# The choice of rows for three steps ahead, moved in front of the copies of y

**Trace summary.** The page is one execution under the profiler, slowest core; times in us unless marked ns, Lnnn a source line. Parts: engine busy times, 40 slices in busy tenths (PEclk is TensorE's granted clock), DMA queues, the critical chain, the costliest instruction groups (busy, mean ns, idle before and its releaser), DMA issues.

```text
span 1008.8 us, 13835 instructions
## 1 busy us (share of the span) xinstructions
PE 878.6 (87%) x4863; PEld 412.4 (41%) x4863; DVE 347.0 (34%) x1014; ACT 199.5 (20%) x362; POOL 157.8 (16%) x133
## 2 busy tenths in 40 slices
PE   4895999989999999899999999898987897998960
PEld 3474745554554444333333333333333333343420
DVE  2233243553456433433232232222321221332326
ACT  5100010120121122122222222221221121222123
POOL 0000082000000112212122222112211121121120
PEclk9598999989999999899999999999998898999995
DMA  9979422063369698899999999999999999998936
GB/s 333 346 269 273 167 76 85 1 260 112 123 257 349 195 384 318 305 344 365 382 374 376 381 388 386 363 370 344 401 389 373 395 379 358 386 372 312 376 69 254
DMA packets 70236, 302.33 MB, mean 300 GB/s; under 512 B 10020, under 2 KB 15348, under 8 KB 45062
## 3 DMA queue, kind: packets, MB, share of 16 engines
q1 hardware_dynamic: 48184, 206.43, 52.9%
q0 software_dynamic: 14208, 38.40, 15.0%
q10 hardware_dynamic: 7776, 56.63, 13.9%
HBM read 279.52 MB, written 35.22 MB: 312 GB/s over the span
## 4 chain that ended last, share of the span: by engine, by line
PE 47%; DMA 35%; DVE 7%; issue 4%; SPq 2%; ACT 1%; DVEq 1%; another core or an unknown queue 1%; POOLq 0%; ACTq 0%
DMA moe_sums<-arena 29%; PE bank L1141 13%; PE bank L1163 7%; PE bank L1088 6%; PE bank L937 5%; PE bank L915 4%; DMA arena<-in_w_exp_up 4%; PE bank L869 3%; PE bank L853 3%; DMA arena<-in_w_ada 2%; SPq L573 1%; DVE arena L1831 1%; PE bank L1152 1%; PE bank L884 1%; PE bank L1108 1%
## 5 line engine op out<-in xcount | busy, mean ns | idle before, releaser
L1141 PE MATMUL bank<-arena 128*32 128x512 f32 (+2 forms) x1616 | 367.4, 624 | 19.5 <-DMA arena<-in_w_exp_up 19.2
L1141 PEld LDWEIGHTS bank<-arena 128*32 128x32 f32 (+2 forms) x1616 | 121.5, 138 | 222.9 <-issue 219.3
L1163 PE MATMUL bank<-arena 128*32 128x512 f32 (+2 forms) x808 | 174.4, 596 | 4.1 <-ACT arena L1456 2.1
L793 POOL DMA_INDIRECT moe_sums<-arena x44 | 75.5, 1715 | 412.0 <-DVE arena L2030 377.8
L1163 PEld LDWEIGHTS bank<-arena 128*32 128x32 f32 (+2 forms) x808 | 57.7, 133 | 85.5 <-issue 81.2
L1469 ACT ACTIVATE arena<-arena 128x1024 f32<-128x1024 f32 x44 | 54.7, 1243 | 157.8 <-DVE arena L1831 157.6
L1830 DVE TENSOR_TENSOR arena<-bank,arena 128x512 f32<-128x512 f32 x48 | 33.3, 693 | 146.3 <-PE bank L1163 117.6
L1819 DVE TENSOR_TENSOR arena<-arena,bank 128x256 f32<-128x256 f32 x48 | 20.3, 423 | 183.1 <-ACT arena L1450 183.1
L869 PEld LDWEIGHTS bank<-arena 128*128 128x128 f32 (+1 forms) x440 | 55.6, 194 | 48.1 <-issue 34.3
L869 PE MATMUL bank<-arena 128*128 128x128 f32 (+1 forms) x440 | 63.0, 287 | 13.4 <-DVE arena L1584 10.6
L915 PE MATMUL bank<-arena 128*128 128x260 f32 x256 | 60.6, 398 | 1.4 <-DVE arena L1613 1.4
(11 more groups left out here) (254 smaller groups left out, 601.2 us busy)
## 6 DMA issues: line engine op xcount, KB each, us to landing
arena<-in_w_exp_gate SPq DMA_DIRECT2D x64, 1024.0 KB, 12.8
arena<-in_w_exp_up SPq DMA_DIRECT2D x64, 1024.0 KB, 30.5
arena<-in_w_exp_down ACTq DMA_DIRECT2D x54, 1024.0 KB, 11.5
arena<-in_w_ada SPq DMA_DIRECT2D x12, 2048.0 KB, 12.5
arena<-in_w_exp_down SPq DMA_DIRECT2D x10, 1024.0 KB, 17.5
arena<-in_w_in SPq DMA_DIRECT2D x2, 2048.0 KB, 23.2
arena<-in_w_in SPq DMA_DIRECT2D x1, 4096.0 KB, 22.0
moe_sums<-arena POOLq DMA_DIRECT2D x8, 512.0 KB, 5.3
```

What stands on the lines that cost most here:

```text
L793: pool.indirect_dma_start(out=sums, out_offset=bass.IndirectOffsetOnAxis(ap=sidx[:, par:par + 1], axis=0), in_=Y[:, (par + NT) % 2, :], in ...
L1141: ins = mm(out[c:c + m], xT[:, k, c:c + m], gu_w[q][:, :, k, :], start=(k == 0), stop=(k == KD - 1), tile_position=(0, c))
L1163: ins = mm(bank[2 + f][c:c + m, :], aT[:, par, k, c:c + m], dn_w[q][:, k, f * 512:(f + 1) * 512], start=(k == 0), stop=(k == 1), tile_posi ...
```

**Old kernel.**

| what | value |
|---|---|
| time, median of 3 runs | 1011.5 us (1008.86 to 1012.75) |
| the profiled execution's own time | 1010.63 us |
| its span | 1008.8 us |
| busy: PE, PEld, DVE, ACT, POOL | 878.6, 412.4, 347.0, 199.5, 157.8 us |
| the chain that ended last | PE 47%, DMA 35% (of it `moe_sums<-arena` 29% of the span), DVE 7%, issue 4% |
| granted TensorE clock, mean | 0.946 |
| DMA share 345:400, 400:500, 500:600, 600:700 us | 0.90, 0.94, 1.01, 0.99 |
| DMA share 700:800, 800:900, 900:1008 us | 1.02, 0.99, 0.73 |
| DMA bytes, 500:900 us | 151.35 MB, mean 378 GB/s |

**Task.**

```python
_, eidx = lax.top_k(jnp.where(emask, biased, -jnp.inf), TOP_K)     # 8 of 64 experts for each token
...
gates = jnp.einsum('tk,tke->te', wts, jax.nn.one_hot(eidx, N_EXPERTS, dtype=jnp.float32))
hg = jnp.einsum('td,edf->tef', t, w_eg)
hu = jnp.einsum('td,edf->tef', t, w_eu)
a = jax.nn.silu(hg) * hu * gates.astype(t.dtype)[:, :, None]
routed = jnp.einsum('tef,efd->td', a, w_ed)
```

**Change tried.** In the 42 planned steps the choice of rows for step w + 3 is called directly behind the gated product of step w, ahead of the copies of y and of the copy of the scatter's indices; before, it came behind both. In the loop it is called ahead of the copy of the scatter's indices; there it already stood ahead of the copies of y. No instruction is added or taken away.

```diff
@@ -2047,6 +2047,7 @@
                 take_rows(w, par, second)
                 rows_of(w + 2, par)
                 gated(n, P, np_, mgate[:, par:par + 1])
+                choose_packed(w + 3)
                 if first:
                     y_sample()
                 else:
@@ -2055,7 +2056,6 @@
 
             for w in range(N_ST):
                 item(w, w % 2, second_at(w), first=(w == 0))
-                choose_packed(w + 3)
                 if w == LIST_STEP - 1:
                     listed_counts()
                 elif w == LIST_STEP:
@@ -2077,8 +2077,8 @@
                     take_rows(w + j, j, 2)
                     rows_of(w + (j + 2), j)
                     gated(n + j, P, (j + NT) % 2, mgate[:, j:j + 1])
+                    choose_listed(w + (j + 3), 1 - j, i * 4 + (2 + 2 * j))
                     keep_rows(w + j, j)
-                    choose_listed(w + (j + 3), 1 - j, i * 4 + (2 + 2 * j))
                     y_step(w + j, j, w + (j - 1))
                 assert loop[0].n == DVE_STEPS, loop[0].n
```

**Estimate beforehand.** It took TensorE as the limit by busy time, with saturated DMA engines and chained scatters close beside it; 1011.5 - 27.7 + about 24 given back = about 1008 us, 8 times in 10 between 998 and 1014 us.

**Outcome.** The edit saved 0.63% of the run time.

The changed kernel took 1004.35 us (median of 17 runs, 999.07 to 1007.75) against 1010.59 us for the kernel before on the same chips (17 runs, 1008.04 to 1013.84). The ratio is 0.9937 with a 95% interval of 0.9924 to 0.9951: 6.2 us, or 0.63%, faster. The profiled execution has a span of 1002.8 us, 6.0 us shorter than the one before.

The account below looks back on a forecast made before the run.

Parts of the forecast that it names:

- the class given 0.33: Whole kernel: the outcome faster by over 0.5%, given a chance of 0.33.
- All of TensorE's 27.7 us of waits for the choice should go, and y is not delayed: Expert steps: the choice fits into VectorE's 3.18 us idle ahead of y's copy, so 27.7 us of TensorE's waits go.
- About 24 us are given back: Saturated stretch: of 27.7 us, about 24 return as longer waits for weights and y waiting for its buffer.
- the buffers of y: Expert steps: y waits for the scatter that frees its buffer, part of the about 24 us given back.
- The next scatter still waits for the last: Expert steps: chained scatters, 12.5 us to land plus about 1.3 us to the next issue, keep the end from moving by 27.7 us.
- About 2 us ahead of 500 us: Ahead of 500 us, where the DMA engines still have room: about 2 us of removed waits stay as gain.
- 1 to 2 us in the loop at the end: Loop at the end, outside the saturated stretch: 1 to 2 us stay as gain.

Follow-up runs that it names:

- half reloads: Each planned weight reload leaves out 1 MB of 3 MB; against the kernel before, old order 953.73 us (ratio 0.9428), new order 932.65 us (0.9228).

**Why the prediction was right, and what it mis-sized.**

The forecast was a small gain, 1008 us out of 1011.5, because the waits that go would come back behind saturated DMA engines. Measured were 6.2 us less (1004.35 against 1010.59 us, ratio 0.9937). Direction and mechanism held; the forecast gain of 3.5 us was about half of what came. A time within 0.5% had the highest chance (0.55); what came, 0.63% faster, lay just beyond it, in the class given 0.33.

**The main cause.** The change frees TensorE from waiting for the choice of rows, which stood on VectorE behind a copy that waits for a scatter to land. It frees 25.9 us of such waits between 490 and 960 us, and there the DMA engines, busy all the time up to 900 us at 374 to 381 GB/s, give no more: waits for weights rise from 19.2 to 29.0 us and waits for gathered rows from 2.6 to 21.7 us. That the DMA load is what takes the gain back is shown by a run: with a third of each planned weight reload left out, the same change took the kernel from 953.7 to 932.7 us, 21.1 us, and TensorE was then busy without a gap from 490 to 700 us. With the full load the change keeps 6.2 us. In the profiles a lead of 6.7 us (how much sooner a scatter starts than in the kernel before) arises from 380 to 490 us, where the DMA share was 0.92 and rose to 0.96; up to 5.5 us more, won by 711 us, is lost again in a wait for weights. That the early lead is the part that is kept is not shown: with the new order in the first 11 planned steps alone the kernel gained only 1.7 us.

"All of TensorE's 27.7 us of waits for the choice should go, and y is not delayed": right. None is left in the profile, and the choice was done 5.2 us ahead of the copy of y in the step looked at.

"About 24 us are given back": right in kind, but with luck in the sum. In the profiles' sums 27.7 us went and 28.9 us came back as the two waits for DMA, so by them nothing of the 27.7 us stays; the gain lies in rows that the forecast had not counted (below). The forecast named weights and the buffers of y. Weights grew by 9.8 us; the larger part, 19.1 us, came as waits for gathered rows, which it had not named.

"The next scatter still waits for the last": as a reason this was wrong. With each scatter freed from the one before it the new order took 1005.9 us and the old 1010.9 us, no faster than with them in a row. (From a landing to the next issue the traces show 1.0 us, not the forecast's 1.3.) Their 12.5 us go with the load on the DMA engines (10.3 us in the new order with a third of each planned reload left out). The Trainium skill says in "DMA: Bandwidth & Descriptors", section "Issuing engines are not separate DMA queues", that transfers started by different engines run on the same 16 DMA engines and interleave. The traces agree: leaving out part of the weights that SyncE loads shortened GpSimd's scatters, in the new order, from 12.6 to 10.3 us.

"About 2 us ahead of 500 us": this term was too small for what the traces show there; a lead of 6.7 us arose by 490 us (5.4 us with the new order in the first 11 planned steps alone, 6.0 us in the new order with freed scatters). Two things were missed. Only waits put down to the choice's own instruction were counted (1.7 us ahead of 490 us), while 3.7, 1.4 and 0.5 us stood under the names of other instructions, which VectorE runs behind the choice to prepare the loop's list; of these 7.3 us, 2.9 are left. And a wait can cost more than its idle time: after a wait of 1.43 us the next 32 gate and up products took 5.34 us, and 3.65 us where the wait was gone. The two make 4.4 + 1.7 = 6.1 us. How much of such a lead lasts to the end is another matter: in the first 11 steps alone, 5.5 us by 490 us ended as a gain of 1.7 us.

"1 to 2 us in the loop at the end": not there. Behind 936 us, where the last of the planned steps and the loop run, TensorE has the same waits in both kernels, 3.4 us, none of them for the choice; the lead was 4.7 us at the 42nd scatter and 5.5 us at the 44th, the last.

**What stays open.** Neither half of the change brings its part by itself. In the first 11 planned steps alone it gave a ratio of 0.9983 (0.9965 to 1.0002), in all others alone 1.0005 (0.9988 to 1.0023), and both together 0.9937. The profiles show that each half does build a lead, with the DMA share at 1 too: at the 25th scatter (near 705 us) it was 6.1 us for the first part alone, 5.3 us for the later part alone and 13.0 us for both (1.7 of them from ahead of the steps that the change touches). Three scatters later, behind waits for weights, 2.0, -1.7 and 6.7 us were left. So waits for weights take back 4 to 7 us in each kernel there; why more than the sum of the two parts is left of both together is not shown. An account of bytes puts the kernels in the same order. From 345 to 700 us the kernel before moved 332 x 145 + 377 x 210 = 127.3 MB (rates in GB/s, times in us, the product in KB), the changed one 130.3 MB, the first part alone 344 x 145 + 374 x 210 = 128.4 MB, the later part alone 330 x 145 + 378 x 210 = 127.2 MB. At 378 GB/s these are leads of 8.0, 2.9 and -0.2 us, in the order of the measured gains (6.2, 1.7 and none). Each rests on one profile, and two executions of the same order lay up to 2.5 us apart at 490 us. Whether the DMA engines themselves or the memory behind them set the rate of 374 to 381 GB/s, no run tells apart.

**What to carry to other kernels.**

When a wait is caused by a slow transfer, taking the wait off an engine makes room only if the DMA engines have any; look at the DMA share stretch by stretch, and where it is about 1 expect the wait to come back under another name. A quick test of what a change would be worth without that limit is to leave out part of the bytes and time both orders. Time the parts of a change together as well as apart: here the two parts gave 1.7 us and nothing, and both together 6.2 us. And look for a delay under the names of whatever runs behind it on the same engine, not only under its own.

**What the runs showed of the hardware.**

Some short waits of TensorE cost about twice their length, through the granted clock; most did not. In the kernel before, a select came after a wait of 1.62 us, and the gate and up products behind it took 5.22 us, where those of the step's first half took 3.64 us. The granted clock in those stretches (us, busy us, clock, DMA share, GB/s):

```profile
608.00:611.50 3.50, 3.50 (x32) 1.00 1.03 413
614.00:617.00 3.00, 3.00 (x17) 0.50 1.03 392
617.00:620.00 3.00, 3.00 (x28) 0.97 0.98 273
```

The stretch from 614 to 617 us ran at 0.50, the lower of the two levels, 1.2 instead of 2.4 GHz, and the one behind it at 0.97. The Trainium skill has both levels in "TensorE: Matmul & The Clock Gate", section "What's actually happening"; the trace agrees with the two values. But of the 18 waits for the choice in this kernel only three (1.62, 1.68 and 2.81 us) were followed by gate and up products that took 1.6 to 1.7 us longer. Behind the other 15, among them waits of 2.16 and 2.66 us, the products took 3.60 to 3.66 us, as without a wait. One of these:

```profile
545.22 0.42 PE L1250 MATMUL bank<-arena 128*32 128x6 bf16 x20 [1.76 <-DVE arena L1979]
...
546.00 3.64 PE L1141 MATMUL bank<-arena 128*32 128x512 f32 x32
```

What tells the two kinds apart, these runs do not show; so half the clock can't be counted behind every wait.

With half reloads the new order had a clock of 1.00 from 345 to 900 us. There the gap of the two profiled spans is 953.0 - 933.0 = 20.0 us; the waits that went are 14.1 us by the profile's sums (2.3 us ahead of 490 us and 11.8 behind it), and the rest, 5.9 us, is close to the fall of TensorE's busy time from 345 us to the end, 556.59 - 551.04 = 5.6 us.

The rate at which the DMA share stood at about 1 was 374 to 381 GB/s with this mix of weights, gathers and adding scatters. The Trainium skill gives 435.2 GB/s as the ceiling of the 16 ports in "DMA: Bandwidth & Descriptors", section "Where 436 GB/s comes from"; no stretch of these runs sustains that (the highest of the stretches above is 413 GB/s, for 3.5 us), and the DMA share stood at about 1 well below it.
